# The first addition of a five-tap convolution on GpSimd instead of VectorE

## The diff under test

The addition of `cmid` and `ctap` leaves VectorE's queue and goes into GpSimd's. GpSimd's loop over the 24 blocks is written out: it makes the low part of the next weight block, then adds the two scaled copies of the block before, and signals VectorE by a new semaphore. VectorE starts on its three multiply-adds at that signal.

```diff
-    mask_ready = sem("masks_ready")
+    mask_ready, two_taps = sem("masks_ready"), sem("two_taps_added")
...
         def conv(j):
             u = j % 2
-            dve.wait_ge(acc_free, QKV + j + 1)
             o = cout[u][:, :]
-            dve.wait_ge(silu_done, j + 1)
-            last = dve.tensor_tensor(o, cmid[u][:, :], ctap[u][:, 0:T], ALU.add)
+            dve.wait_ge(two_taps, j + 1)
             for k in (1, 3, 4):
-                dve.drain()
+                if k > 1:
+                    dve.drain()
                 last = dve.scalar_tensor_tensor(o, cpad[u][:, k:k + T], convw[:, j * 5 + k:j * 5 + k + 1], o,
                                                 ALU.mult, ALU.add)
             last.then_inc(conv_done, 1)
...
-            pool_segment(pool, "qkv")
+
+            def add_two_taps(j):
+                pool.wait_ge(acc_free, QKV + j + 1)
+                pool.wait_ge(silu_done, j + 1)
+                pool.tensor_tensor(cout[j % 2][:, :], cmid[j % 2][:, :], ctap[j % 2][:, 0:T], ALU.add
+                                   ).then_inc(two_taps, 1)
+
+            for j in range(24):
+                split_lo(pool, Blk(QKV + j + 1, 0))
+                if j > 0:
+                    add_two_taps(j - 1)
+            add_two_taps(23)
```

## The computation

```python
def depthwise_conv_centred(x, w):
    K, C = w.shape            # K = 5 for q, k, v
    r = K // 2
    return lax.conv_general_dilated(
        x, w[:, None, :].astype(x.dtype), window_strides=(1,), padding=[(r, r)],
        dimension_numbers=("NWC", "WIO", "NWC"), feature_group_count=C)
...
h = rmsnorm(h_res, norm1_w[l])
proj = h @ w_in[l]
(q, k, v, z, ...) = jnp.split(proj, SPLIT_POINTS, axis=-1)
...
qkv = jax.nn.silu(depthwise_conv_centred(jnp.concatenate([q, k, v], axis=-1), conv_w)).astype(f32)
qc, kc, vc = jnp.split(qkv, [DN_QK, 2 * DN_QK], axis=-1)
qc = l2norm(qc.reshape(Bsz, L, DN_HEADS, DN_DK)) * (DN_DK ** -0.5)
kc = l2norm(kc.reshape(Bsz, L, DN_HEADS, DN_DK))
```

## Where the time went without the edit

| what | value |
|---|---|
| time, median of 3 runs | 2701.85 us (2696.86 to 2705.45) |
| time of the profiled execution | 2697.03 us |
| its span in the trace | 2695.2 us |
| PE busy | 2602.4 us, 97% |
| DVE busy | 1437.5 us, 53% |
| POOL busy | 1088.5 us, 40% |
| ACT busy | 992.4 us, 37% |
| L1130, the addition in question | 24 instructions, 24.9 us, mean 1039 ns |
| L1133, the three multiply-adds | 72 instructions, 73.7 us, mean 1024 ns |
| L526, low part of the weights | 351 instructions, 881.1 us, mean 2510 ns |

### One profiled run, no edit

How to read it: one execution, slowest core, us unless ns; L and a number is a source line. 1 busy time by engine, 2 the same in 40 slices (tenths; PEclk the granted TensorE clock), 3 DMA queues, 4 the chain that set the end, 5 groups by cost and what they waited for, 6 DMA issues and landing times.

```text
span 2695.2 us, 47520 instructions
## 1 busy us (share of the span) xinstructions
PE 2602.4 (97%) x17677; PEld 2262.6 (84%) x17677; DVE 1437.5 (53%) x2082; ACT 992.4 (37%) x1819; POOL 1088.5 (40%) x555
## 2 busy tenths in 40 slices
PE   7999899899999999999899999999999999999999
PEld 7987898878987788887877689999999976788887
DVE  6774767524357542426688547335566234635533
ACT  6655434232222422224244752222243366422222
POOL 3335343234444444444535134444444311444443
PEclk9999999999999999999999999999999999999999
DMA  3223010232222322223201012222222200222222
GB/s 112 79 72 93 14 14 13 56 116 86 93 93 86 100 92 99 93 94 101 71 32 48 2 48 86 94 86 92 88 86 87 79 17 2 94 94 94 93 94 101
DMA packets 88948, 201.82 MB, mean 75 GB/s; under 512 B 36292, under 2 KB 38390, under 8 KB 88800
## 3 DMA queue, kind: packets, MB, share of 16 engines
q1 hardware_dynamic: 84884, 192.79, 22.1%
q10 hardware_dynamic: 3916, 6.98, 0.7%
HBM read 193.81 MB, written 5.92 MB: 74 GB/s over the span
## 4 chain that ended last, share of the span: by engine, by line
issue 57%; PE 20%; POOL 14%; POOLq 4%; DVE 3%; ACT 2%; DMA 0%; DVEq 0%; SPq 0%; ACTq 0%
POOL wl L526 13%; PE ps L555 11%; PE ps L1396 5%; POOLq L2571 2%; PE ps L1513 1%; POOL xbl L2580 1%; PE ps L1512 1%; PE ps L2208 1%; POOLq L131 0%; ACT dec L1648 0%; DMA masks<-in_masks 0%; POOLq L2579 0%; ACT dec L1655 0%; PE ps L1005 0%; POOLq L2568 0%
## 5 line engine op out<-in xcount | busy, mean ns | idle before, releaser
L526 POOL TENSOR_TENSOR wl<-wraw,wh 128x1024 fp32r<-128x1024 f32 x351 | 881.1, 2510 | 1180.6 <-ACT wh L518 1180.6
L518 ACT ACTIVATE wh<-wraw 128x1024 fp32r<-128x1024 f32 x351 | 370.3, 1055 | 516.9 <-PE ps L555 507.5
L555 PE MATMUL ps<-xah,wh 128*128 128x264 f32 (+1 forms) x2576 | 479.4, 327 | 11.6 <-POOL wl L526 4.8
L555 PE MATMUL ps<-xah,wl 128*128 128x264 f32 (+1 forms) x2576 | 472.5, 324 | 0.0
L555 PE MATMUL ps<-xal,wh 128*128 128x264 f32 (+1 forms) x2576 | 470.7, 323 | 1.0 <-DVE xal L930 0.7
L555 PEld LDWEIGHTS ps<-xah,wh 128*128 128x128 f32 x2576 | 389.6, 189 | 63.7 <-issue 14.4
L555 PEld LDWEIGHTS ps<-xal,wh 128*128 128x128 f32 x2576 | 388.8, 188 | 42.1 <-DVE xal L930 2.3
L555 PEld LDWEIGHTS ps<-xah,wl 128*128 128x128 f32 x2576 | 390.0, 189 | 39.7
L760 DVE TENSOR_TENSOR res<-res,stage 128x512 f32 (+3 forms) x112 | 82.6, 737 | 411.5 <-ACT stage L679 411.5
L679 ACT ACTIVATE stage<-ps 128x512 f32<-128x512 f32 (+1 forms) x128 | 77.1, 603 | 483.4 <-PE ps L555 322.4
L555 PE MATMUL ps<-xbh,wh 128*128 128x264 f32 (+1 forms) x1076 | 206.4, 334 | 5.3 <-POOL wl L526 5.1
(11 more groups left out here) (415 smaller groups left out, 3404.2 us busy)
## 6 DMA issues: line engine op xcount, KB each, us to landing
wraw<-in_w SPq DMA_DIRECT2D x352, 512.0 KB, 3.3
res<-in_x SPq DMA_DIRECT2D x4, 528.0 KB, 5.8
z_out<-stage ACTq DMA_DIRECT2D x8, 256.0 KB, 2.1
z_again<-z_out ACTq DMA_DIRECT2D x1, 2048.0 KB, 11.2
res<-in_x ACTq DMA_DIRECT2D x1, 2048.0 KB, 17.2
out<-res SPq DMA_DIRECT2D x8, 256.0 KB, 4.1
block_out<-yy SPq DMA_DIRECT2D x18, 56.0 KB
block_in<-mt SPq DMA_DIRECT2D x60, 8.0 KB
```

Of the source, the lines that this page charges most:

```text
L518: act.activation(wh[:, s * DM:(s + 1) * DM], wraw[:, s * DM:(s + 1) * DM], ACT.Copy).then_inc(hi_done, 1)
L526: pool.tensor_tensor(wl[:, s * DM:(s + 1) * DM], wraw[:, s * DM:(s + 1) * DM], wh[:, s * DM:(s + 1) * DM].bitcast(F32), ALU.subtract).then ...
L555: mm = pe.matmul(ps[:, to + h, 0:width], ws[:, s * DM + kk * P:s * DM + (kk + 1) * P], x[:, x0:x0 + width], start=(h not in [o[0] for o in ...
```

## Measured

The edit hardly moved the run time (+0.35%).

The kernel with the change took 2710.13 us (median of 20 runs, 2700.93 to 2716.7) against 2700.65 us before (20 runs on the same chip, 2694.79 to 2705.74). The ratio is 1.0035, with a 95% interval of 1.0025 to 1.0045: slower by 9.5 us, where about 3.5 us was forecast; the interval reaches from 6.8 to 12.2 us. The profiled execution is the second quickest of the 20, at 2701.23 us.

The account below looks back on a forecast made before the run. TensorE was taken to bound the q, k, v stage; later sums in seven or eight late blocks cost 3 to 5 us, nothing got shorter, so about +3.5 us on 2701.85 gave 2705 us, range 2698 to 2713.

Parts of the forecast that it names:

- the sum gets about 0.8 us later and nothing on the path gets shorter: Last third of the q, k, v stage: GpSimd's sum ready at about 158.2 to 158.3, 0.8 us later; no path gain.
- the path is reached only in the last third, for 3 to 5 us: q, k, v stage: convolution delays TensorE only in its last third, seven or eight blocks at 0.4 to 0.7 us.
- The forecast wait, for the multiplication: Last third of the stage: the small spreading matmul waits for VectorE's multiplication, 6.2 us in five places before, then longer.
- waits near the inversions shrink: Where VectorE also inverts norms, some of TensorE's 6.2 us of waits could shrink; faster overall had chance 0.05.
- what VectorE is spared in the other blocks is off the path: q, k, v stage: TensorE is always busy, so sparing VectorE about 1 us in each of 24 blocks gains nothing.
- The strongest way to a slower end: Last eight blocks: multiply-adds stretched 2 us by weight subtraction, TensorE waits 1.5 us more each, 12 us, about 2714 us; slower 0.15.

## Looking back

### Why the prediction was right about the late blocks and too small in its size

**What happened.** The change made the kernel slower by 0.35% (2710.13 against 2700.65 us), 9.5 us where the forecast had added 3.5. Two things cost. In the late blocks the sum comes 0.7 us later, and TensorE waits for what hangs on it. And GpSimd's additions hold up VectorE, so that VectorE's work of the earlier blocks and its inversion of the first norms reach TensorE late as well. Together they lengthen the traced stage by 5.5 us. The forecast of 2705 us had a range of 2698 to 2713 and 0.80 for a difference within 0.3%: the time lies in the range because the range was four times as wide as the step forecast, and the likeliest class was missed by 1.4 us.

**That the sum gets about 0.8 us later and nothing on the path gets shorter: right.** GpSimd stands in its weight subtraction until about 0.8 us after the copies are ready, and then needs 1.3 to 1.35 us for the addition, against an estimate of 1.24. The Trainium skill (GPSIMD Engine Reference, "Elementwise — side-by-side cycle accounting") gives 2.6 cycles an element at 1.2 GHz for an operation with two inputs, by which 528 elements come to an estimated 1.14 us; the trace's 1.31 to 1.35 us decides. From copies to multiply-adds it is 2.1 us in the late blocks, where it was 1.4. In the early ones VectorE's queue comes to them late in any case (5.0 us behind the copies in one block, where it was 5.7). That lateness costs by itself is shown by the kernel with only the last eight additions on GpSimd: its multiply-adds there still take 2.46 us but start 2.1 us behind the copies, TensorE's waits for VectorE's multiplication rise from 6.2 to 8.3 us, and the stage loses 2.4 us. With only half of the columns on GpSimd, which lessens lateness and hold-ups together, the stage lost 2.2 us and the time was 0.10% above.

**That the path is reached only in the last third, for 3 to 5 us: right in size, in part for another reason.** From 148 us on the traced stage lost 3.9 us. The forecast wait, for the multiplication, rose by 2.5 us (6.2 to 8.7). The other 1.2 us arise where TensorE waits 0.98 us for the inverted first norms, a wait that the kernel before does not have: VectorE's cast and subtraction for them took 2.48 and 1.67 us beside GpSimd's work, where they had taken 0.43 and 0.70. With the first sixteen additions alone on GpSimd this loss is there, with the last eight alone it is not. The prediction had held possible that waits near the inversions shrink.

**That what VectorE is spared in the other blocks is off the path: the step that failed.** VectorE was not spared, and it had no time to give. In the first blocks it used 0.69 us for the addition and 4.46 for the three multiply-adds; after the change the multiply-adds alone took 5.33. There the chain reaches TensorE in another way: ScalarE's SiLU waits for the convolution, and behind it in ScalarE's queue stand the rounding of the next weights and the squares for the norms. TensorE, full before from 60 to 140 us, is idle for 1.1 of the corresponding 80 us: 0.3 for split weights, 0.4 for squares, 0.3 for a small operation of VectorE's own. 1.6 us are lost before 110 us, on which the prediction had put nothing. That full busy time of TensorE did not mean slack elsewhere shows in the kernel in which VectorE does its addition twice, and GpSimd none: VectorE, busy before for 36.9 of 40 us, fell behind by about 0.8 us per block, and 3.9 us were lost by 110 us. That kernel was 0.63% slower.

**Why VectorE's operations get longer.** In these traces a VectorE operation with two inputs in SBUF and GpSimd's addition or subtraction do not run side by side; one waits for the other's end. In one traced block of the change the subtraction takes 0.4 us more than its 2.40 alone, because a multiply-add is under way; the addition that follows takes 1.80 us instead of 1.3; and the three multiply-adds end 0.57 us after the addition does (74.08 against 73.51), 2.9 us later than alone, where in the kernel before they lost 2.0 us to the subtraction by itself. That it is GpSimd's presence and no dependency was tested: with GpSimd adding two constant tiles, read by nobody, the 72 multiply-adds took 93.4 us instead of 73.7, and the time went up by 0.53%. The Trainium skill (SBUF — State Buffer, "SBUF: two separate sides") describes the pair of ports between the two as "an exclusive lock, not a bandwidth split", which the one that starts first keeps for the whole instruction; the trace agrees, with waits in both directions.

**The strongest way to a slower end, multiply-adds stretched by 2 us in each late block and 2714 us, did not come about.** Late in the stage three of them still took 2.46 us. The stretching is in the first blocks and where VectorE inverts norms.

**What lies beyond the stage.** The traced stage lost 5.5 us, and the median 9.5 us. The profiled execution was quick for this kernel, with a mean granted clock of 0.991, where the 20 executions had 0.987 in the middle. How much the clock is worth shows in the stretch behind the stage, where the same 2486 matmuls took 281.11 us at 0.98 and 285.80 at 0.96, and in the 20 executions: seven at 0.987 took 2710.5 us on average and four at 0.991 2702.8, about 2 us for each 0.001. On the second chip the mean granted clock over all executions was lower in the slower kernels: 0.9897 before, 0.9891 with the last eight additions on GpSimd, 0.9881 with the first sixteen, 0.9876 with additions that nobody reads, 0.9864 with VectorE adding twice. The change had 0.9878 on the first chip. Were the kernel before at 0.9897 there too, the difference of 0.0019 would be worth about 4 us at that rate, an estimate; at the 1.4 us for each 0.001 that the kernel before's own executions on the other chips give, it is 2.7 us. In one traced case the order of things is seen: with the small matmul moved to the middle of the next block, TensorE waited 3.65 us and then ran at a mean of 0.71 for 10 us. That the 4 us outside the traced 5.5 are a lower clock, drawn by longer waits, is likely by this; no run isolated it, and it stays open.

### What to carry to other kernels

Moving a cheap operation to an idle engine pays only if its result comes as early as before: here the idle engine was busy with its own periodic work at just that moment and slower, and the result came 0.7 us later in the late blocks, where TensorE waits for it. Ask what the two engines do to each other: in the first blocks GpSimd's addition took from VectorE in hold-ups what it had given it, and even an addition that nobody used cost 0.53%. A bottleneck engine that is busy all the time does not show that the others have slack: look at how full they are in the same stretch (here 36.9 of 40 us). Moving a wait to a later place can bring out the next link of the same chain: with the small spreading matmul issued 3 us later, TensorE waited 3.65 us at one place for a multiplication that stood behind other work in VectorE's queue, and the kernel was 0.25% slower than before. Look at what stands ahead in that queue before counting the gain.

### What the runs showed of the hardware that was not expected

- VectorE is held up by GpSimd also with small tiles, and in an operation with one input: a cast of 48 by 528 went from 0.43 to 2.48 us, and a subtraction with two inputs from 0.70 to 1.67, beside GpSimd's subtraction of 128 by 1024 and its addition of 128 by 528. VectorE's multiplication that reads one input from PSUM kept its 0.70 us beside the same subtraction.
- In the kernel with the small matmul moved, the granted clock was 0.71 over the 10 us after 3.65 us without a matmul, and groups of eight matmuls took 1.96 us instead of 1.13. By that clock (an estimate) the wait cost about 2.9 us more.
- The same addition done twice on VectorE, 24.8 us more work on an engine that is busy for 53% of the kernel, cost 14.6 us in the median, more than half of it.
